# Touching every input part with 64 bytes ahead of ScalarE's first load

**Profile.** One profiled execution on the slowest core, in us unless ns is written; L12 is line 12 of the kernel. 1 busy time (PEld: TensorE's weight loads), 2 busy tenths in 40 slices (PEclk: granted clock), 3 DMA queues, 4 the chain that ended last, 5 costly groups with the idle time before them and its releaser, 6 DMA issues.

```text
span 466.0 us, 5974 instructions; the slowest of 8 cores (463.5 to 466.0 us)
## 1 busy us (share of the span) xinstructions
PE 456.8 (98%) x2340; PEld 382.2 (82%) x2340; DVE 336.5 (72%) x337; ACT 291.0 (62%) x314; POOL 0.2 (0%) x4
## 2 busy tenths in 40 slices
PE   7999999999999999999999999999999999999995
PEld 4888888888888888888888999888888788888884
DVE  4796987540597886763625789798855799998973
ACT  4867765161645638553535987777655888777644
POOL 0000000000000000000000000000000000000000
PEclk8999999999999999999999999999999999999998
DMA  7938041231042051434226999999996679999921
GB/s 201 333 108 223 2 145 45 82 109 72 24 156 91 1 180 32 150 101 173 90 91 188 324 328 333 340 339 342 339 340 208 259 219 325 323 344 335 348 91 47
DMA packets 14684, 90.66 MB, mean 195 GB/s; under 512 B 1728, under 2 KB 2240, under 8 KB 4672
## 3 DMA queue, kind: packets, MB, share of 16 engines
q1 hardware_dynamic: 13648, 88.35, 56.4%
q10 hardware_dynamic: 1008, 1.93, 1.6%
HBM read 89.74 MB, written 0.52 MB: 194 GB/s over the span
## 4 chain that ended last, share of the span: by engine, by line
PE 94%; DVE 2%; DMA 1%; issue 1%; ACT 1%; SPq 0%; ACTq 0%
PE ps L371 54%; PE ps L358 13%; PE ps L395 10%; PE ps L845 6%; PE ps L550 2%; PE ps L663 1%; DMA x_raw<-x_t 1%; PE ps L599 1%; PE ps L539 1%; PE ps L384 1%; DVE sn L1058 1%; PE ps L525 1%; PE ps L789 1%; PE ps L770 1%; PE ps L526 1%
## 5 line engine op out<-in xcount | busy, mean ns | idle before, releaser
L889 DVE TENSOR_TENSOR W_lo<-raw,W_hi 128x2048 fp32r<-128x2048 f32 x77 | 174.8, 2287 | 48.8 <-ACT W_hi L1397 48.8
L1397 ACT ACTIVATE W_hi<-raw 128x2048 fp32r<-128x2048 f32 x77 | 146.5, 1916 | 42.7 <-PE ps L371 29.5
L371 PE MATMUL ps<-W_hi,X_hi 128*128 128x512 f32 x172 | 68.8, 400 | 0.0
L371 PE MATMUL ps<-W_hi,X_lo 128*128 128x512 f32 x172 | 67.2, 391 | 0.0
L371 PE MATMUL ps<-W_lo,X_hi 128*128 128x512 f32 x172 | 67.0, 389 | 0.0
L371 PEld LDWEIGHTS ps<-W_hi,X_lo 128*128 128x128 f32 x172 | 32.3, 188 | 7.1
L371 PEld LDWEIGHTS ps<-W_hi,X_hi 128*128 128x128 f32 x172 | 32.3, 188 | 6.3 <-issue 0.2
L371 PEld LDWEIGHTS ps<-W_lo,X_hi 128*128 128x128 f32 x172 | 32.4, 188 | 6.2
L371 PE MATMUL ps<-W_hi,x2T_hi 128*128 128x512 f32 x88 | 35.2, 400 | 0.0
L371 PE MATMUL ps<-W_hi,x2T_lo 128*128 128x512 f32 x88 | 34.5, 392 | 0.0
L371 PE MATMUL ps<-W_lo,x2T_hi 128*128 128x512 f32 x88 | 34.3, 390 | 0.0
(11 more groups left out here) (255 smaller groups left out, 863.6 us busy)
## 6 DMA issues: line engine op xcount, KB each, us to landing
raw<-weights SPq DMA_DIRECT2D x78, 1024.0 KB, 13.2
x_raw<-x_t SPq DMA_DIRECT2D x2, 1024.0 KB, 14.2
x_raw<-x_t SPq DMA_DIRECT2D x4, 256.0 KB, 6.5
x_raw<-x_t SPq DMA_DIRECT2D x2, 512.0 KB, 9.4
F_raw<-forget SPq DMA_DIRECT2D x1, 576.0 KB, 13.6
X<-x_own ACTq DMA_DIRECT2D x1, 512.0 KB, 10.2
gfin<-g_final_rows ACTq DMA_DIRECT2D x1, 512.0 KB, 10.3
F_raw<-forget SPq DMA_DIRECT2D x1, 448.0 KB, 16.5
```

The costliest lines, as they stand in the source:

```text
L371: mm = pe.matmul(bank, a(kx + k), w, start=(first and k == 0 and n == 0), stop=(last and k == 3 and n == 2), skip_group_check=True)
L889: dve.tensor_tensor(W_lo[s][:], raw[RAW_SLOT[u]][:], W_hi[s][:].bitcast(F32), ALU.subtract).then_inc(sem["w_lo"], 1)
L1397: return act.activation(dst, src, func, **kw)
```

**Starting point.**

| what | value |
|---|---|
| time, median of 3 runs | 466.96 us (466.62 to 467.32) |
| the profiled execution's own time | 467.91 us |
| its span, slowest core (core 0) | 466.0 us |
| spans of the other cores | 463.5 to 464.5 us |
| TensorE busy | 456.8 us, 98% of the span |
| share of TensorE in the chain that ended last | 94% |
| first real matmul, cores 0, 4, 7 | 8.04, 6.08, 8.23 us |
| granted TensorE clock of core 0, 5 to 7.5, 7.5 to 10, 10 to 15, 15 to 20 us | 1.00, 0.71, 0.80, 1.00 |
| granted TensorE clock of core 4 in each of these stretches | 1.00 |
| `vec` from issue to landing, core 0 | 3.0 us |
| all bytes moved on core 0 | 90.66 MB |

**Reference program.**

```python
def reference(x, mem, g_mix, w_in, lb_table, g_hgrn, w_gate, ...):
    h = rms_norm(x, g_mix[l])
    q_a, f_a, i_a, o_a, q_b, k_b, v_b = jnp.split(h @ w_in[l], IN_OFFSETS, axis=-1)
    y_a = hgrn2_mixer(q_a, f_a, i_a, o_a, lb_all[l], g_hgrn[l])
    y_b = stick_breaking_mixer(q_b, k_b, v_b)
    gate_a, gate_b = jnp.split(jax.nn.sigmoid(h @ w_gate[l]), 2, axis=-1)
    merged = gate_a * (y_a @ w_proj_a[l]) + gate_b * (y_b @ w_proj_b[l])
    x = x + merged @ w_out[l]
    x = x + cross_attention(...)
    x = x + swiglu(...)
    return rms_norm(x, g_final)
```

**Patch.** ScalarE issues one more DMA, ahead of the load of `vec`: for each of the eight parts of `x_t` it reads the first 16 columns of row 0 (64 bytes) into partitions 0 to 7 of `R`. Nothing reads these values. ScalarE waits for its landing before it writes `R` for the first time.

```diff
 SEMS = """
-vec_in ident_in negm_in mask_in xa0_in ...
+touched vec_in ident_in negm_in mask_in xa0_in ...
@@ the ScalarE program @@
+            act.dma_start(R[0:KT, 0:16], xT[:, 0, 0:16]).then_inc(sem["touched"], 16)
             act.dma_start(vec[:], vecs).then_inc(sem["vec_in"], 16)
             forget_hi(0)
             act.wait_ge(sem["vec_in"], 16)
@@
             act.preload_act_table_set(LOG_EXP)
+            act.wait_ge(sem["touched"], 16)
             act.wait_ge(sem["norm0_pe"], 1)
             rsqrt_mean(R[:], wide(6), D, "r_ready")
```

More of the change, by code:

```diff
@@ L122 @@
 SEMS = """
-vec_in ident_in negm_in mask_in xa0_in xa1_in x0_in x1_in x2_in x3_in x4_in x5_in f0_in f1_in f2_in f3_in f4_in f5_in
+touched vec_in ident_in negm_in mask_in xa0_in xa1_in x0_in x1_in x2_in x3_in x4_in x5_in f0_in f1_in f2_in f3_in f4_in f5_in
 raw0_in raw1_in raw2_in raw3_in raw4_in raw5_in raw6_in raw7_in raw8_in raw9_in raw10_in xown_in gfin_in
```

**Predicted.** TensorE carried 94% of the chain that ended last, the change acting only on the start. Gains of 0.2 us from the start and 0.3 us from the clock drop, about 0.5 us, gave 466.4 us, range 465.1 to 467.7 us.

**Effect.** Change in run time: +0.28%.

The changed kernel takes 468.37 us (median of 20 runs) where the kernel before, timed again beside it, takes 466.88 us: a ratio of 1.0028, 95% interval 1.0021 to 1.0036. It is slower by about 1.3 us. A few executions, of the kernel before and of the experiments, were far longer for reasons that lie outside the kernel; the ratios and the counts of runs leave them out, the medians do not.

A forecast was written before the change was run, and what follows sets the result against it.

The forecast's parts named there:

- The load of the vectors would land at about 4.1 us, still ahead of the input: At the kernel's start, the added issue moves the vectors' landing from about 3.7 to about 4.1 us, before core 0's input.
- The issue costs 395 ns: On ScalarE at the start, issuing the eight added 64-byte reads takes 395 ns and delays the vectors' load by that.
- The touch opens the input and brings it 0.42 us sooner: If first-touch delay holds up the input, early reads begin it 0.42 us sooner; half is kept, 0.2 us.
- The rival: the vectors queue behind stalled touches and hold up X_hi, 468.3 us: Vectors land with or after the input, delaying X_hi 1 to 2 us on every core; slower by over 0.2%: chance 0.19.
- An avoided clock drop is worth about 1.5 us to a core, and the median time holds little of it: Core 0's lower clock after its idle start costs about 1.5 us; avoiding part of the drop was counted as 0.3 us.
- An earlier start is mostly lost again in waits for later parts: On TensorE, 2 us of earlier start gains only about 1.0 us, as an early core waits for later input parts.

**Why the prediction was wrong.**

**Main cause.** The added DMA takes ScalarE 0.58 us to issue, and this moves the issue of the gain vectors' load from 0.74 us, ahead of the first load of the input, to 1.36 us, behind it. With the core's first input load already issued the vectors then need 3.7 to 6.1 us to land, in place of 2.8 to 4.1 us. They land 0.2 to 1.0 us after that input load, and the first X_hi (the input's high share, which every real matmul needs) waits for them on all eight cores. With no touch at all and only the vectors' load issued at 1.29 us, the kernel took 468.25 us, ratio 1.0032 (1.0020 to 1.0045), the whole loss of the change (1.0028).

**How a late load becomes time.** On more cores TensorE falls to the lower clock for a while, after it has idled between its warm-up and its first real matmul. In the eight executions profiled (both kernels and six variants) nine cores of 64 fell: they had idled 1.82 to 2.56 us, and none of the others more than 1.80 us. The nine span 465.4 to 466.4 us, the others at most 464.8 us. The runs without a trace are judged by that span alone. Each time is that of the slowest of eight cores, so one such core is enough. A core of 465.4 us or more was there in 19 of 20 runs of the changed kernel, but in 10 of 37 of the kernel before, timed beside the experiments. One more warm-up matmul brought the changed kernel to 466.69 us and one such run in 11, with the vectors as late as ever. With that matmul in both, changed over unchanged is 0.9996 / 0.9984 = 1.0012, against 1.0028 without it: roughly 0.7 us of the 1.3 us are the clock, and 0.6 us the rest. The two ratios are each uncertain by 0.0010, so the split is rough. The rest fits a later start: in the profiles with the extra matmul the changed kernel's latest core begins at 8.44 us, keeps its clock and spans 464.8 us, and the unchanged kernel's latest begins at 7.77 us and spans 464.0 us. But the changed kernel also has the touch in it, so that a cost of the touch itself is not excluded.

The steps, one by one:

- *The load of the vectors would land at about 4.1 us, still ahead of the input.* This is the step that failed. I moved the landing by the time of one issue, 395 ns, and kept the 3.0 us from issue to landing. That duration was measured with the queue's only load issued ahead of the input. In the changed kernel the vectors landed at 5.0 to 7.5 us, after the first half part of the input on every core, by 0.2 to 1.0 us. The trace of before already had the warning: the first half part of the input, issued only 0.42 us after the vectors, took 3.3 to 6.1 us.
- *The issue costs 395 ns.* Mis-sized: 0.55 to 0.58 us. With 395 ns the vectors would have been issued about level with the input's first load, at 1.15 us; they came 0.17 to 0.21 us behind it.
- *The touch opens the input and brings it 0.42 us sooner.* Not shown. The first half part landed at a mean of 6.27 us over the eight cores before and 5.87 us after, but at 5.75 us with no touch and the vectors late, at 6.05 us with a touch that reads the vectors, and at 5.79 us in the kernel before with one more warm-up matmul, whose loads are those of before. So the mean moves by 0.5 us from one execution to another with the loads unchanged. Within one kernel the cores lie between 4.5 and 7.3 us. Even a real head start would have been hidden, since X_hi waited for the vectors. The reading behind this step, that the other cores got the input sooner than core 0 did in 5.93 us, holds for six of the seven; core 7 needed 6.12 us.
- *The rival: the vectors queue behind stalled touches and hold up X_hi, 468.3 us.* Its time came out and X_hi was held up, but by 0.2 to 1.0 us beyond the input, where 1 to 2 us was said, and not for that reason. With the touch moved to the vectors' own rows the kernel took 468.35 us, and without one 468.25 us: nothing had to stall in front of them. It was also given too little chance.
- *An avoided clock drop is worth about 1.5 us to a core, and the median time holds little of it.* About right: core 4 and core 1 of the changed kernel, at 466.4 and 466.2 us, stand 1.8 to 2.0 us above core 2, which started within 0.15 us of them and kept its clock. But I used it only as something to gain. In the kernel before 10 of 37 runs had such a core, so there was little to gain and much to lose.
- *An earlier start is mostly lost again in waits for later parts.* This fits what the extra warm-up matmul did: it made some cores start later (the four earliest at 6.4 to 7.3 us, where the two earliest of before stood at 5.8 and 6.1 us) and their kernel was still faster, 466.04 us.

The Trainium skill, "DMA: Bandwidth & Descriptors", section "Latency and other measured facts", gives HBM's access latency as 0.2 us on average and 2 us at high load. The trace agrees in kind: the same 24 KB took 2.8 to 4.1 us to land when issued just ahead of the input's first load, and 3.6 to 6.3 us when issued 0.13 us behind it. No run here tells waiting at the memory from waiting in the DMA engines.

The same page of the Trainium skill, section "Queues, rings and completion order", has each DMA engine take turns between the queues a packet at a time. I would infer from it that a small load on a queue of its own is held up only briefly. The 3.7 us of core 3 in the changed kernel would fit that, the 6.1 us of cores 1 and 4 hardly; no run here shows how long a packet of the other queue took, so this stays open.

**What stays open.** With the vectors first and the touch second the kernel was at 1.0016 (1.0006 to 1.0026), and 7 of its 12 runs had a core of 465.4 us or more, though the vectors were early; of the kernel before, timed beside it, 3 of 17 runs had one. Whether the touch disturbs the input's landing, or this is chance, was not tested. Nor was why the input's first load takes 3.3 us on one core and 6.1 us on another.

**What to carry to other kernels.**

At the start of this kernel the first loads landed in the order of their issue, and a duration from issue to landing held only for the place in the order where it was measured. So issue a small load that the first computation needs ahead of the large ones, and put nothing in front of it without looking at what it then falls behind: here 0.6 us of issue was enough. Where the metric is the slowest of eight cores, count in how many runs some core falls to the lower clock, rather than read it off one profile, and cover the wait for the first data with matmuls that keep the clock: one more of them took the kernel before to 0.9984.

**What the runs showed of the hardware.**

- The same 24 KB load on its own queue took 2.8 to 4.1 us when issued at 0.74 us and 3.6 to 6.3 us when issued at 1.29 us, with the input's first load issued at 1.15 us between the two.
- The first piece of the weights (192 KB, SyncE's queue), the vectors and the two halves of the first input part landed in the order of their issue on all 64 cores profiled, whichever queue held the vectors. The weights' piece, issued at 0.73 us, landed 2.3 to 4.0 us later; it did not keep vectors issued at 0.74 us from landing 0.1 to 0.2 us behind it.
- Nine of 64 cores fell to the lower clock after the warm-up, all with 1.82 to 2.56 us of idle time before the first real matmul; the others had at most 1.80 us (by the profile, which models the ends of matmuls). The idle time has two ends: in the kernel with the vectors late and no touch the same six warm-up matmuls, begun at 1.31 us, took 4.27 us on core 0, which fell, and 5.49 us on core 4, which did not, though its first real matmul came later (8.43 against 7.93 us).
- The moment of the fall differs. On that core 0 the warm-up ended at 5.58 us, and the granted clock was a mean of 0.63 between 7.5 and 8 us. On core 1 of the changed kernel it ended at 6.50 us, and the clock was 0.97 between 9 and 9.5 us and 0.50 in the next half microsecond. The Trainium skill, "TensorE: Matmul & The Clock Gate", section "What's actually happening", says that the activity monitor runs free and does not start anew with the kernel; these rows fit that.
- A mean clock over the whole span hides the drop: core 4 of the changed kernel shows 0.996, with 0.66 between 7.5 and 10 us; cores of the kernel before that never left 1.00 in their first 20 us show 0.996 too (cores 1 and 7).
